# A two-layer transformer trunk on eight cores: attention's first scores moved into the last q/k piece, pooled products moved into attention's steps, moving sums in two parts

## The chip, the cores and the metric

The kernel runs on the 8 cores of one Trainium2 chip. Each core works on its own two context sequences of 256 tokens and its own sample of 1024 tokens; the cores exchange nothing. The metric is the device time of the slowest core, in microseconds, as the median of the runs.

## What is computed

Two layers, each with adaLN modulation, a mixer of three parallel groups, and a dense SwiGLU. Cut to what matters here:

```python
h = rms_norm(x, norm1_g[l]) * (1.0 + sc1) + sh1
p_pool, p_q, p_k, p_v, p_uv = jnp.split(h @ w_in[l], SPLITS, axis=-1)
pooled = multiscale_pool(p_pool)         # moving averages of 2, 4, 8, 16 tokens, less the token itself
y_a = jnp.einsum('blgc,gcd->blgd', pooled, w_pool[l]) * pool_scale[l]
q1, q2, k1, k2 = rope(q, k)              # axial rotation, for the 1024 sample tokens
p = softmax(q1 @ k1) - lam * softmax(q2 @ k2)
y_b = rms_norm(p @ v, subln_g[l]) * (1.0 - lam_init)
y_c = chunk_spatial_gating(p_uv, ...)    # gelu, layer norm, a 128x128 product for each chunk
x = x + g1 * (concat([y_a, y_b, y_c]) @ w_out[l])
x = x + g2 * ((silu(gate) * up) @ w_ffn_out[l])
```

The 1024 sample tokens attend to themselves and to 256 cached keys; the context sequences to themselves. The lambda of each layer is made of exponentials of sums over four small vectors.

## The kernel before, in words

All 1536 tokens of a core (features on partitions) stay in SBUF, as three tiles of 512: t = 0 is the context, t = 1 and 2 the sample. Weights stream through a ring of four slots (`RING`) in pieces of 256 columns, each issued by GpSimd when the last product of the slot's former piece is done. Every engine has a program written out by hand (`pe_program`, `act_program`, `dve_program`, `pool_program`, `sp_program`), and the order of the work is the order of that code. Engines wait for each other by semaphores. For the 8 banks of PSUM, `psum.take` gives what the bank's former owner must have done: a product waits until its bank is evicted. TensorE takes its instructions in order, so one product that waits for a bank holds up all that stand behind it.

One layer's mixer goes through these stages:

1. *The token loop* (t = 0, 1, 2): gelu input of the gating group (`sgv`, banks 6 and 7), two products of the pooling group (`("p1", l, 0, half, t)`, evicted by ScalarE into the padded buffer `PP`), four of the values (`v`, evicted by VectorE). Then six products `u`, evicted by ScalarE with a gelu (L1094), and the gate of tile 0. `next_bank()` deals banks 0 to 4 in turn for all of them. ScalarE's gelu of the gating input of tile t waits until VectorE has normalised that of tile t - 1 (`dve_vn`).
2. *The q/k pieces*, in the order 3, 1, 4, 2 (pieces 3 and 4 are keys, 1 and 2 queries). Each has six groups of 8 matmuls 128x128x512 (L516). ScalarE copies a group of t > 0 to `XB` (L948), TensorE multiplies that with a permutation (`rope`, banks 6 and 7), VectorE multiplies the group (L1239) and the permuted one (L1241) with cosines and sines, and GpSimd adds the two (L1631). The group's bank is free after L1239. In between stand the gates of tiles 1 and 2, and a chain that bounds the scores' exponents: `bound_sums`, `bound_max`, `bound_turn` (TensorE), `bound_prod` (VectorE, L1298 and L1301), `bound_root` (ScalarE), `bound_neg` (VectorE), `bound_spread` (TensorE, one matmul, L598), `bound_bias` (VectorE). Batch 0 (heads 0 and 1) is done in these pieces, batch 1 in attention.
3. *The pooling.* VectorE forms the moving sums by `shift_add` (L1244) of shifted copies of `PP`, and `pool_finish` scales the edges, divides and subtracts (L1257 to L1262). Half j = 0 (windows 2, 4) takes two shift-adds, j = 1 (windows 8, 16) four. All cover the 1584 padded columns at once: j = 0 behind the token loop, j = 1 scattered over the q/k pieces. After the last q/k group TensorE multiplies the pooled tiles by the 128x128 group weights (six matmuls, L717), and ScalarE evicts the six with a scale (L1108).
4. *Attention*: 88 steps g, grouped into 12 units of 10 or 2 steps (one head and one half of the queries, or one head of the context). Step g issues the two score products of step g + 2 (L612, L613, into banks 0, 1 or 2, 3), then the value products of step g (`pv`, L628, banks 4 to 6), of which some are held back at the start of a unit (`HOLD`, `PV_AT`). ScalarE does one exponential of 128x1024 for each step (L1024). Bank 7 is used in turn by whatever else TensorE has there: `bound_turn` (step 6) and `bound_spread` (step 12) of batch 1, the adaLN products of layer 0 (`ADA_MM`, `ADA_TURN`: from step 3 on), and the transposition of each unit's output. VectorE's work in this stage is a list sorted by step (`todo`); `unit_out` (L1375 to L1390) is its longest part.
5. *w_out*, then the feed-forward part.

The exponentials' destination `EB` lies over the buffers of the moving sums, so it can be written only when pooling is done.

## Time and profile before

| | us |
|---|---|
| median of 3 runs | 1340.94 (1339.89 to 1382.48) |
| the profiled execution, device time | 1338.25 |
| its span, slowest core (core 2) | 1336.7 |
| spans of the 8 cores | 1332.2 to 1336.7 |
| TensorE busy | 1206.8 (90%) |
| VectorE busy | 549.7 (41%) |
| ScalarE busy | 546.9 (41%) |
| GpSimd busy | 129.6 (10%) |

The span runs from the first to the last instruction of a core. Layer 0's token loop, q/k pieces and attention lie at about 70 to 131, 131 to 188 and 188 to 292 us from its start, layer 1's at 717 to 768, 768 to 827 and 827 to 926. In rows of the timeline the first two numbers are the start and the time of the merged instructions, "x" is their number, and the bracket is how long the engine had been idle before them and what ended that.

### The profile page before, as it was taken

What the parts mean: (1) busy time and instruction counts of PE and PEld (TensorE: products, weight loads), DVE (VectorE), ACT (ScalarE), POOL (GpSimd) and SP (SyncE); (2) the same over time, 40 slices, a digit from 0 to 9 for tenths busy, and PEclk for the clock granted to TensorE, in tenths of its full rate; (3) what the DMA queues carried; (4) which work ended last, traced back from release to release, by engine and by line L of the source; (5) the groups of instructions that cost most, each with busy time, mean ns of one, the idle gap of its engine ahead of it and who ended that gap; (6) DMA issues with size and microseconds to landing.
All of it is one profiled execution on the core that took longest, in us unless ns stands there. A gap on an engine that the chain in (4) does not pass through costs nothing.

```text
span 1336.7 us, 22075 instructions; the slowest of 8 cores (1332.2 to 1336.7 us)
## 1 busy us (share of the span) xinstructions
PE 1206.8 (90%) x7269; PEld 602.7 (45%) x7370; DVE 549.7 (41%) x983; ACT 546.9 (41%) x790; POOL 129.6 (10%) x199
## 2 busy tenths in 40 slices
PE   1389988899899999999988988888999999999995
PEld 0144445654344444444434544555444444444443
DVE  0246857755412222212244686675541111112345
ACT  1374589875511111101136457997561111111112
POOL 1100340000001111000001033000000000000000
PEclk9999999999999999999999998999999999999998
DMA  9933224350555757522225322000024322323215
GB/s 172 230 81 65 63 56 90 67 94 16 84 100 100 123 101 126 94 44 44 45 42 95 64 56 57 2 2 1 14 51 71 56 51 44 63 44 53 51 28 189
DMA packets 35241, 94.60 MB, mean 71 GB/s; under 512 B 5568, under 2 KB 9024, under 8 KB 35136
## 3 DMA queue, kind: packets, MB, share of 16 engines
q0 software_dynamic: 24336, 75.41, 33.5%
q1 hardware_dynamic: 10800, 17.78, 4.0%
q8 instruction: 67, 1.10, 0.3%
q14 instruction: 38, 0.31, 0.1%
HBM read 158.09 MB, written 10.49 MB: 126 GB/s over the span
## 4 chain that ended last, share of the span: by engine, by line
PE 76%; ACT 7%; DVE 5%; DMA 5%; issue 5%; SPq 1%; DVEq 0%; ACTq 0%; POOL 0%; POOLq 0%
PE PS L798 28%; PE PS L825 9%; PE PS L781 6%; PE PS L758 6%; PE PS L628 5%; PE PS L516 5%; ACT ARENA L1024 4%; DMA X<-xin 3%; PE PS L835 3%; PE PS L532 3%; PE PS L612 3%; PE PS L548 2%; PE PS L848 2%; PE PS L866 1%; DVE ARENA L1244 1%
## 5 line engine op out<-in xcount | busy, mean ns | idle before, releaser
L798 PE MATMUL PS<-HY,RING 128*128 128x512 bf16 x1690 | 374.3, 379 | 3.6 <-DVE ARENA L1442 1.2
L798 PEld LDWEIGHTS PS<-HY,RING 128*128 128x128 bf16 x1728 | 168.1, 98 | 202.2 <-issue 4.2
L1034 ACT ACTIVATE XB<-PS 128x512 bf16<-128x512 f32 x132 | 70.7, 597 | 370.8 <-PE PS L798 323.7
L1024 ACT ACTIVATE ARENA<-PS,NBA 128x1024 bf16<-128x1024 f32 x176 | 185.8, 1111 | 12.0 <-PE PS L613 11.4
L1442 DVE TENSOR_TENSOR ARENA<-PS,XB 128x512 bf16<-128x512 f32 x132 | 84.5, 685 | 245.1 <-PE PS L798 180.7
L902 ACT ACTIVATE SQ<-X 128x512 bf16<-128x512 f32 (+1 forms) x116 | 70.5, 620 | 245.0 <-DVE X L1435 178.5
L1435 DVE SCALAR_TENSOR_TENSOR X<-PS,MOD,X 128x512 f32<-128x512 f32 x90 | 67.5, 750 | 173.5 <-PE PS L835 127.9
L516 PE MATMUL PS<-HY,RING 128*128 128x512 bf16 x556 | 129.7, 379 | 7.8 <-DVE TMPF L1239 3.4
L825 PE MATMUL PS<-ARENA,RING 128*128 128x512 bf16 x564 | 125.6, 379 | 2.5 <-DVE ARENA L1442 1.4
L628 PE MATMUL PS<-ARENA 128*128 128x129 bf16 x1408 | 110.4, 224 | 0.3 <-ACT ARENA L1024 0.3
L628 PEld LDWEIGHTS PS<-ARENA 128*128 128x128 bf16 x1408 | 82.5, 99 | 36.3 <-issue 33.9
L781 PE MATMUL PS<-HY,RING 128*128 128x512 bf16 x376 | 85.2, 384 | 5.3 <-DMA RING<-w_ffn_in 4.9
L612 PE MATMUL PS<-ARENA 64*128 64x512 bf16 (+1 forms) x192 | 68.3, 370 | 23.0 <-ACT ARENA L1024 17.4
L825 PEld LDWEIGHTS PS<-ARENA,RING 128*128 128x128 bf16 x576 | 55.9, 98 | 71.1 <-issue 4.8
L516 PEld LDWEIGHTS PS<-HY,RING 128*128 128x128 bf16 x576 | 53.7, 97 | 63.5 <-issue 8.0
L916 ACT ACTIVATE HY<-TMPF,MOD,A 128x512 bf16<-128x512 f32 x92 | 69.1, 803 | 12.4 <-DVE TMPF L1200 10.3
L1676 POOL DMA_DIRECT2D RING<-w_ffn_in x44 | 23.3, 529 | 496.6 <-PE PS L798 237.3
L613 PE MATMUL PS<-ARENA 64*128 64x512 bf16 (+1 forms) x192 | 69.4, 375 | 0.0
L465 PE MATMUL PS<-SQ,ONES 128*128 128x512 bf16 x68 | 28.0, 424 | 38.1 <-ACT SQ L902 37.7
L781 PEld LDWEIGHTS PS<-HY,RING 128*128 128x128 bf16 x384 | 37.8, 99 | 51.6 <-issue 7.5
L1172 DVE COPY MROW<-PS 128x256 f32<-128x256 f32 x24 | 10.1, 422 | 112.9 <-PE PS L444 112.7
L758 PE MATMUL PS<-HY,RING 128*128 128x512 bf16 x190 | 56.0, 379 | 0.1
(162 smaller groups left out, 1227.9 us busy)
## 6 DMA issues: line engine op xcount, KB each, us to landing
RING<-w_ffn_in POOLq DMA_DIRECT2D x44, 512.0 KB, 5.7
RING<-w_ada POOLq DMA_DIRECT2D x20, 512.0 KB, 7.6
RING<-w_in POOLq DMA_DIRECT2D x18, 512.0 KB, 7.2
RING<-w_ffn_out POOLq DMA_DIRECT2D x16, 512.0 KB, 5.2
X<-xin SPq DMA_DIRECT2D x12, 512.0 KB, 27.4
STG<-w_ada POOLq DMA_DIRECT2D x12, 512.0 KB, 8.8
ARENA<-w_ada POOLq DMA_DIRECT2D x10, 512.0 KB, 11.9
RING<-w_out POOLq DMA_DIRECT2D x8, 512.0 KB, 6.0
```

The costliest lines, as they stand in the source:

```text
L516: ins = e.matmul(PS[:, bk, :], ring(pk)[:, k, col0:col0 + 128], HY[:, k, tile(t)], start=(k == 0), stop=(k == 7))
L612: e.matmul(PS[:, sbk, o0:o0 + w], KT[0:64, h, kcs], QT[0:64, h, qcs], start=True, stop=True)
L613: ins = e.matmul(PS[:, sbk + 1, o0:o0 + w], KT[64:128, h, kcs], QT[64:128, h, qcs], start=True, stop=True)
L628: ins = e.matmul(PS[:, O_BANK + b, (c % 3) * 129:(c % 3) * 129 + 129], EB[:, (g % 6) * 2 + br, blk * 128:(blk + 1) * 128], VT[:, ch, h, 0: ...
L758: ins = e.matmul(PS[:, bk, :], ring(pk)[:, k, m % 2 * 128:m % 2 * 128 + 128], mixed(k, t), start=(k == 0), stop=(k == 7))
L781: ins = e.matmul(PS[:, bk, :], ring(pk)[:, k, j % 2 * 128:j % 2 * 128 + 128], HY[:, k, tile(t)], start=(k == 0), stop=(k == 7))
L798: ins = e.matmul(PS[:, base + t, :], slot[:, k, jj * 128:jj * 128 + 128], HY[:, k, tile(t)], start=(k == 0), stop=(k == 7))
L825: ins = e.matmul(PS[:, banks[t], :], ring(pk)[:, k, m % 2 * 128:m % 2 * 128 + 128], ACTB[:, kk, tile(t)], start=(kk == 0), stop=False)
L902: e.activation(out=SQB[n % 4][:, 0:hi - lo], in_=X[:, m, lo:hi], func=AF.Square).then_inc(*act_sq.up((tag, t, m)))
L1024: e.activation(out=EB[:, eb:eb + 2, :], in_=PS[:, sbk:sbk + 2, :], func=AF.Exp, scale=0.125, bias=NBA[:, U["nb"]:U["nb"] + 1]).then_inc(*p ...
L1034: e.activation(out=XB[:, b, :], in_=PS[:, psum.bank(key), :], func=AF.Silu).then_inc(*psum.empty(key))
L1442: e.tensor_tensor(out=ACTB[:, j, tile(t)], in0=PS[:, psum.bank(key), :], in1=XB[:, len(ffn_done) % 3, :], op=ALU.mult).then_inc(*psum.empt ...
```

## The change

Five edits, in both layers:

- **Moving sums in two parts.** `pool` gets a part: part 0 covers the padded columns 0 to 544 (the context), part 1 the rest. Part 0 of half j = 0 is done in the token loop behind tile 0, part 0 of j = 1 behind tile 1, part 1 of j = 0 behind the token loop, and part 1 of j = 1 in six steps over the q/k pieces 3, 1 and 4. The zeros of the padding of layer 0 are written at the program's start.
- **Pooled products in attention.** The six matmuls stand in the steps 1, 3, 5, 16, 18 and 19, all in bank 7. VectorE evicts them (`ev_pooled`). The first adaLN pair of layer 0 moves from the steps 3 and 5 to 9 and 11, the second batch's bound from 6, 12 to 7, 13.
- **First scores early.** The six groups of piece 2 get the banks 0, 1, 2, 3, 4, 7 instead of the next five in turn. `scores(l, 0)` follows its fifth group and `scores(l, 1)` its sixth, and ScalarE does the exponentials 0 and 1 between its copies of the last two groups. `bound_spread` moves from behind the fourth group to behind the second, into bank 4. The sixteenth `rope` of a layer uses bank 6 instead of 7.
- **Value products held.** The first unit's are held by two steps, and at most one step in four catches up.
- **Lambda.** Its exponential comes after the six gelus instead of ahead of them, its last operations on VectorE behind the gate of tile 0.

The diff, cut to what the text speaks of:

```diff
+    PM_STEPS = (1, 3, 5, 16, 18, 19)
-    ADA_MM = dict(zip((3, 15, 27, 39, 51, 60, 70, 80), range(8, 24, 2)))
+    ADA_MM = dict(zip((9, 15, 27, 39, 51, 60, 70, 80), range(8, 24, 2)))
-    HOLD = {}
+    HOLD = {0: 2}
...
         while held and len(PV_AT[g]) < 2 and g >= held[0] + (HOLD[held[0]] if held[0] in HOLD else 0):
+            if len(PV_AT[g]) == 1:
+                if g - doubled < (4 if g < 10 else 1):
+                    break
+                doubled = g
...
-            bank = 6 + n % 2
+            bank = 6 if n % 16 == 15 else 6 + n % 2
...
+        def pooled_mm(l, j, t):
+            key = ("pm", l, j, t)
+            e.wait_ge(*dve_pool.at((l, j, min(t, 1), 1)))
+            for w in psum.take(key, 7):
+                e.wait_ge(*w)
+            e.matmul(PS[:, 7, :], WPBD[:, l * 2 + j, :], POOLED[:, j, tile(t)], start=True, stop=True)
...
-                        group(key, ("in", l, i), half * 128, t)
+                        group(key, ("in", l, i), half * 128, t, (0, 1, 2, 3, 4, 7)[n] if i == 2 else None)
+                        if i == 2 and n >= 4:
+                            scores(l, n - 4)
...
-                        if i == 2 and n == 3:
-                            bound_spread(l, 0, next_bank())
+                        if i == 2 and n == 1:
+                            bound_spread(l, 0, 4)
...
-            scores(l, 0)
-            scores(l, 1)
             for g in range(len(STEPS)):
...
+                if g in PM_AT:
+                    pooled_mm(l, *PM_AT[g])
-                if g == 6:
+                if g == 7:
                     bound_turn(l, 1, 7)
-                if g == 12:
+                if g == 13:
                     bound_spread(l, 1, 7)
...
                         ev_qk(l, i, half, t)
+                        if i == 2 and half == 1 and t > 0:
+                            exp(l, t - 1)
...
-                 e.activation(out=POOLED[:, j, tile(t)], in_=PS[:, psum.bank(key), :], func=AF.Copy,
...
+        def ev_pooled(l, j, t):
+            e.tensor_scalar(out=POOLED[:, j, tile(t)], in0=PS[:, 7, :], scalar1=SVT[:, 56 + 2 * l + j:57 + 2 * l + j], scalar2=None,
+                            op0=ALU.mult).then_inc(*psum.empty(key))
...
                 sgv_normed(l, t)
                 if l == 0 and t == 0:
                     norm(0, 1, 2, range(8))
+                if t < 2:
+                    for step in range(4 + 2 * t):
+                        pool(l, t, 0, step)
...
+                        if i == 1 and n == 2:
+                            pool(l, 1, 1, 1)
+                        if i == 4 and n == 0:
+                            pool(l, 1, 1, 3)
                         if i == 4 and n == 1:
-                            pool(l, 1, 3)
+                            pool(l, 1, 1, 4)
                         if i == 4 and n == 2:
                             bound_prod(l, 0)
+                            pool(l, 1, 1, 5)
                         if i == 4 and n == 3:
-                            pool(l, 1, 4)
                             bound_neg(l, 0)
-                            pool(l, 1, 5)
```

How the order changes, at three places. First TensorE in layer 1, from the last group of piece 4 to the first of piece 2 (L516 and L522 are the groups, PM the permutation of `rope`, HALF2 the bound's sums). Before:

```order
L516 MATMUL PS<-HY,RING 128x512 [waits ring_in2,bank_empty3,act_hy]
L516 MATMUL PS<-HY,RING 128x512 [waits act_hy] x7
L506 MATMUL PS<-XB,PM 128x512 [waits bank_empty6,act_ln]
L577 MATMUL PS<-HALF,SQ 128x2 [waits act_sq]
L577 MATMUL PS<-HALF,SQ 128x2 x3
L516 MATMUL PS<-HY,RING 128x512 [waits ring_in3,bank_empty4,act_hy]
L516 MATMUL PS<-HY,RING 128x512 [waits act_hy] x7
```

Now:

```order
L522 MATMUL PS<-HY,RING 128x512 [waits ring_in2,bank_empty0,act_hy]
L522 MATMUL PS<-HY,RING 128x512 [waits act_hy] x7
L512 MATMUL PS<-XB,PM 128x512 [waits bank_empty6,act_ln]
L583 MATMUL PS<-HALF,SQ 128x2 [waits act_sq]
L583 MATMUL PS<-HALF,SQ 128x2 x3
L522 MATMUL PS<-HY,RING 128x512 [waits ring_in3,bank_empty0,act_hy]
L522 MATMUL PS<-HY,RING 128x512 [waits act_hy] x7
```

Piece 2 now begins in bank 0 in both layers, and since the pooled products no longer take banks in turn, the turn stands elsewhere in layer 1: there the group just ahead of it has bank 0 as well.

Second VectorE in layer 0, in the token loop behind tile 0 (X,STG is the norm of tile 2, the CAST evicts the values of tile 1, BN_STATS to TMPF,GN normalise tile 1). Before:

```order
L1200 TENSOR_TENSOR TMPF<-X,STG 128x512 x8
L1359 CAST ARENA<-PS 128x4x128 x4
L1320 BN_STATS ST<-TMPF 128x6 x4
L1323 BN_AGGR ST<-ST 128x2 x4
L1331 TENSOR_SCALAR TMPF<-TMPF,ST 128x256 x4
L1334 TENSOR_TENSOR ARENA<-TMPF,GN 128x1024
```

Now:

```order
L1209 TENSOR_TENSOR TMPF<-X,STG 128x512 x8
L1253 TENSOR_TENSOR ARENA<-ARENA 128x543
L1253 TENSOR_TENSOR ARENA<-ARENA 64x541
L1268 TENSOR_TENSOR ARENA<-ARENA,EDGE 64x2x8 x2
L1275 SCALAR_TENSOR_TENSOR POOLED<-ARENA,INVW 64x512
L1268 TENSOR_TENSOR ARENA<-ARENA,EDGE 64x2x8 x2
L1275 SCALAR_TENSOR_TENSOR POOLED<-ARENA,INVW 64x512
L1374 CAST ARENA<-PS 128x4x128 x4
L1335 BN_STATS ST<-TMPF 128x6 x4
L1338 BN_AGGR ST<-ST 128x2 x4
L1346 TENSOR_SCALAR TMPF<-TMPF,ST 128x256 x4
```

Eight operations of the pooling now stand ahead of the values' evictions and of the normalisation of tile 1.

Third TensorE in layer 0's attention (L612 with L613, L620 with L621 are a pair of scores; SEL is the adaLN's second product, IDF,SQ the `bound_spread`). Before, the steps 11 to 13, from the last value products of step 11:

```order
L628 MATMUL PS<-ARENA 128x129 [waits bank_empty2]
L628 MATMUL PS<-ARENA 128x129 x7
L612 MATMUL PS<-ARENA 128x512 [waits bank_empty0]
L613 MATMUL PS<-ARENA 128x512
L598 MATMUL PS<-IDF,SQ 128x8 [waits bank_empty7,dve_nb]
L612 MATMUL PS<-ARENA 128x512 [waits bank_empty2]
L613 MATMUL PS<-ARENA 128x512
```

Now, the end of step 11 to step 14:

```order
L461 MATMUL PS<-SEL,MROW 128x4 [waits bank_empty7]
L461 MATMUL PS<-SEL,MROW 128x4
L620 MATMUL PS<-ARENA 128x512 [waits bank_empty0]
L621 MATMUL PS<-ARENA 128x512
L620 MATMUL PS<-ARENA 128x512 [waits bank_empty2]
L621 MATMUL PS<-ARENA 128x512
L604 MATMUL PS<-IDF,SQ 128x8 [waits bank_empty7,dve_nb]
L620 MATMUL PS<-ARENA 128x512 [waits bank_empty0]
```

`bound_spread` now follows the adaLN's second product by two steps in the same bank 7, where six steps and the `bound_turn` lay between them.

## Rows read from the trace of the kernel before

**Rows 1.** Busy time in one stretch of layer 0's attention (us, instructions)

```profile
215.00:290.00 75.00, 68.86 (x814) 44.97 (x813) 49.89 (x105) 69.32 (x77) 6.33 (x12) 1.00 0.47 84
```

**Rows 2.** Who TensorE waited for, 118 to 188 us: total, times, longest

```profile
PE PS L516 <- ACT ARENA L1094: 2.1, 1, 2.1
...
PE PS L516 <- DVE TMPF L1239: 1.3, 1, 1.3
```

**Rows 3.** The same for 755 to 827 us

```profile
PE PS L516 <- DVE TMPF L1239: 2.1, 2, 1.3
```

**Rows 4.** Timeline of VectorE, layer 0, token loop and pooling

```profile
103.17 1.28 DVE L1359 CAST ARENA<-PS 128x512 bf16<-128x512 f32 x2
...
126.51 3.70 DVE L1244 TENSOR_TENSOR ARENA<-ARENA 128x1583 f32<-128x1583 f32 x2
...
130.78 0.74 DVE L1260 SCALAR_TENSOR_TENSOR POOLED<-ARENA,INVW 64x512 bf16<-64x512 f32 x1
```

**Rows 5.** Timeline of ScalarE, layer 0, tile 2 of the token loop

```profile
112.30 1.28 ACT L984 ACT_TABLE_LOAD   x1 [2.90 <-DVE ARENA L1334]
...
114.52 1.08 ACT L929 ACTIVATE ARENA<-PS 128x512 f32<-128x512 f32 x2
```

**Rows 6.** Timeline of TensorE, layer 0, the values of tile 2

```profile
111.29 7.07 PE L532 MATMUL PS<-RING,HY 128*128 128x512 bf16 x32
```

**Rows 7.** Timeline of TensorE, layer 1, last group of piece 4, first of piece 2

```profile
807.03 1.89 PE L516 MATMUL PS<-HY,RING 128*128 128x512 bf16 x8
...
809.07 1.89 PE L516 MATMUL PS<-HY,RING 128*128 128x512 bf16 x7
```

**Rows 8.** Timeline of VectorE, layer 1, from the third rotation of piece 4

```profile
809.24 0.69 DVE L1241 TENSOR_TENSOR TMPF<-PS,ROPES 128x512 f32<-128x512 f32 x1 [0.54 <-PE PS L506]
809.85 0.40 DVE L1298 TENSOR_REDUCE NR<-PS 8x2 f32<-8x256 f32 x1
810.35 1.00 DVE L1301 TENSOR_TENSOR NR<-NR 8x1 f32<-8x1 f32 x1
811.28 0.67 DVE L1239 TENSOR_TENSOR TMPF<-PS,ROPEC 128x512 f32<-128x512 f32 x1
...
816.99 1.28 DVE L1262 SCALAR_TENSOR_TENSOR POOLED<-ARENA,INVW 64x1024 bf16<-64x1024 f32 x1
```

**Rows 9.** Timeline of TensorE: three long waits elsewhere

```profile
354.27 12.07 PE L781 MATMUL PS<-HY,RING 128*128 128x512 bf16 x47 [4.87 <-DMA RING<-w_ffn_in]
702.30 0.59 PE L478 MATMUL PS<-XB,ONES 128*128 128x512 bf16 x1 [4.25 <-DVE XB L1423]
716.83 0.38 PE L478 MATMUL PS<-XB,ONES 128*128 128x512 bf16 x1 [2.78 <-DVE XB L1423]
```

**Rows 10.** Busy time behind those waits; the clock is third from the end

```profile
354.00:358.00 4.00, 3.73 (x11) 1.38 (x12) 0.11 (x1) 0.00 (x0) 0.00 (x0) 0.57 0.00 0
...
718.00:720.00 2.00, 1.95 (x10) 0.93 (x10) 0.90 (x2) 1.89 (x3) 0.00 (x0) 1.00 1.01 168
```

**Rows 11.** Timeline of TensorE, the last q/k group of each layer

```profile
182.07 1.89 PE L516 MATMUL PS<-HY,RING 128*128 128x512 bf16 x8
...
819.99 1.89 PE L516 MATMUL PS<-HY,RING 128*128 128x512 bf16 x8
```

**Rows 12.** Timeline of ScalarE, start of attention in layer 0, then 1

```profile
185.56 3.58 ACT L1108 ACTIVATE POOLED<-PS,SVT 128x512 bf16<-128x512 f32 x6
189.19 3.12 ACT L1024 ACTIVATE ARENA<-PS,NBA 128x1024 bf16<-128x1024 f32 x3
192.69 1.11 ACT L1024 ACTIVATE ARENA<-PS,NBA 128x1024 bf16<-128x1024 f32 x1 [0.37 <-PE PS L613]
...
831.19 1.11 ACT L1024 ACTIVATE ARENA<-PS,NBA 128x1024 bf16<-128x1024 f32 x1 [0.37 <-PE PS L613]
```

**Rows 13.** Timelines of VectorE and ScalarE, layer 0's attention, steps 11 to 18

```profile
206.56 0.75 DVE L1390 SCALAR_TENSOR_TENSOR TMPF<-TMPF,LAM 128x512 f32<-128x512 f32 x1
...
210.31 1.11 ACT L1024 ACTIVATE ARENA<-PS,NBA 128x1024 bf16<-128x1024 f32 x1 [0.77 <-PE PS L613]
```

More of the change, by code:

```diff
@@ L396, in build @@
     PV_AT = []
-    held = []
+    held, doubled = [], 0
     for g, (U, kc) in enumerate(STEPS):
@@ L614, in scores @@
             ins.then_inc(*psum.fill(key))
+        def pooled_mm(l, j, t):
[3 more added lines that the diff above has]
+                e.wait_ge(*w)
+            e.matmul(PS[:, 7, :], WPBD[:, l * 2 + j, :], POOLED[:, j, tile(t)], start=True, stop=True).then_inc(*psum.fill(key))
         def pv(l, g):
@@ L708, in pe_program @@
                 rope(waiting.pop())
-            for j in range(2):
-                for t in range(NT):
-                    e.wait_ge(*dve_pool.at((l, j)))
-                    bk = next_bank()
-                    key = ("pm", l, j, t)
-                    for w in psum.take(key, bk):
-                        e.wait_ge(*w)
-                    e.matmul(PS[:, bk, :], WPBD[:, l * 2 + j, :], POOLED[:, j, tile(t)], start=True, stop=True
-                             ).then_inc(*psum.fill(key))
             while sums:
@@ L1265, in pool @@
-        def pool(l, j, step):
-            if j == 0 and step == 0:
-                shift_add(PA, PP[:, 0, :], 1, PADW, -1, 0)
-                shift_add(PB, PA, 2, PADW - 1, -1, 1, 64, 128)
+            if part == 0:
+                out, averaged, own = POOLED[p0:p1, j, 0:512].rearrange("p (s w) -> p s w", w=256), seqs(src, 0, 256), seqs(PJ, 0, 256)
+            else:
+                out, averaged, own = POOLED[p0:p1, j, 512:1536], src[:, 552:1576], PJ[:, 552:1576]
+            e.scalar_tensor_tensor(out=out, in0=averaged, scalar=INVW[p0:p1, j:j + 1], in1=own, op0=ALU.mult,
+                                   op1=ALU.subtract).then_inc(*dve_pool.up((l, j, part, half)))
@@ L1269, in pool @@
+        def pool(l, j, part, step):
+            lo, hi = ((0, 544), (544, PADW))[part]
+            if step == 0:
+                e.wait_ge(*pad_zero.at(l))
+                for t in ((0,), (1, 2))[part]:
+                    e.wait_ge(*psum.emptied(("p1", l, 0, j, t)))
+            if step == 0:
+                shift_add(PA, PP[:, j, :], lo + 1, hi, -1, 0)
             if j == 0 and step == 1:
-                pool_finish(l, 0, 0, PA)
-                pool_finish(l, 0, 1, PB)
-            if j == 1 and step == 0:
-                shift_add(PA, PP[:, 1, :], 1, PADW, -1, 0)
+                shift_add(PB, PA, lo + 2, hi - 1, -1, 1, 64, 128)
@@ L1274, in pool @@
             if j == 1 and step == 1:
[L1275 removed]
+                shift_add(PB, PA, lo + 2, hi - 1, -1, 1)
             if j == 1 and step == 2:
[L1277 removed]
+                shift_add(PA, PB, lo + 4, hi - 3, -2, 2)
             if j == 1 and step == 3:
[L1279 to L1283 removed]
+                shift_add(PB, PA, lo + 8, hi - 7, -4, 4, 64, 128)
@@ L1285, in bound_max @@
+            if step == (2, 4)[j]:
+                pool_finish(l, j, 0, part, PA)
+            if step == (3, 5)[j]:
+                pool_finish(l, j, 1, part, PB)
         def bound_max(l, batch):
```

86 lines of the change are left out of this document (42 added, 44 removed).

## The prediction

> **What bounds the kernel now.** I read the busy times first, then who TensorE waits for in the stages that the change touches, then the timelines of the engines there. In attention ScalarE and TensorE are nearly even (69.3 and 68.9 of 75 us [rows 1]), but the chain is ScalarE's: three exponentials take 3.12 us [rows 12], 1.04 each, and ScalarE stops only where a score is late (0.77 us [rows 13]). So what brings the first exponential forward counts in full, and what holds TensorE counts where its lead of two steps is used up. In the token loop and the q/k pieces TensorE is the bound, with few waits: in layer 0 2.1 us for the gelus and 1.3 for VectorE's rotation [rows 2], in layer 1 2.1 for VectorE [rows 3]. Elsewhere nothing is edited, and what is there starts relative to the products ahead of it, so a shift passes to the end whole. All working is against the profiled execution, 1338.25 us (its span 1336.7 and 1.55 around it). The median of the runs is 2.69 above it; I add that at the end.
>
> **1. Attention starts earlier (gain).** Before, the last q/k group ends 1.73 after its start at 182.07, at 183.80 (8 matmuls of 0.216, as 32 take 7.07 less the tail [rows 6]; the row's 1.89 includes the modelled tail) [rows 11]. Then come six pooled products, ScalarE's six evictions (3.58 us), and the exponentials from 189.19; the fourth runs at 192.69 [rows 12], 8.9 us after the group. In layer 1 that is 831.19 - 821.72 = 9.5. Now exponential 0 runs while TensorE does the last group and ends about 0.4 after it. Behind it ScalarE has the last copy and its square, 1.2 together (an estimate from the evictions' 0.60 each), then exponentials 1 and 2 (2.1), and the fourth follows 3.8 after the group's end (the sum is 3.7, and 0.1 for a semaphore). Gain 5.1 in layer 0, 5.7 in layer 1. The row 831.19 is in layer 1 the first of four waits of about 0.4 for scores; with the early lead I take half of them as gone, 0.7. What is late next: the third score pair waits for exponential 0 and for TensorE's last bound sums, and is done in time. The two pairs of scores between the groups cost TensorE 0.2 ahead of the last group, in both layers.
>
> **2. Token loop, layer 0 (loss).** Part 0 of j = 0 stands ahead of the values' evictions. By 3.70 for two shift-adds of 1583 columns [rows 4], about 1.04 ns a column and 0.2 fixed, one of 543 costs 0.77; with 0.74 for each closing operation on 512 columns [rows 4], edges and the waits between dependent steps it is 3.7 in all. VectorE is busy from 103.17 on [rows 4], so all of it is passed to the normalisation of tile 1, for which ScalarE waits at 112.30; behind that stand a table load and a gelu, and the pooling groups' evictions at 114.52 [rows 5]. They move to 118.2, the first of them ends at 118.8. The fourth of the value groups needs just that bank and wants to start at about 116.5 (three quarters of 7.07 behind 111.29) [rows 6]: a wait of 2.3. Part 0 of j = 1 (four shift-adds, 5.6) then delays tile 2's normalisation, and with it the gelus: the sixth u group starts 0.65 later than before although the 2.1 of [rows 2], partly the lambda's place, is gone from there. Part 1 of j = 0 ends about 1.9 later, so the gate's evictions, and with them the banks of piece 3, are late: 1.1 more. The 1.3 of [rows 2] at piece 1 goes, as the shift-add ahead of it is 1039 columns instead of two of 1583 and 1581. Sum +0.5; bounds -1.5 (all of the delay lies in idle time) and +2.5 (the waits add up and nothing is given back).
>
> **3. Token loop and pieces 3 and 1, layer 1 (gain).** Here VectorE is idle between the values' evictions, so part 0 costs the tile's chain 0.5 and 1.2, all of it inside ScalarE's and TensorE's slack, and VectorE reaches the gate 1.5 earlier. The rotation's 2.1 [rows 3] and a wait of 0.3 at the gate go: -2.4. Bounds -2.4 and 0.
>
> **4. Piece 2 in fixed banks (loss).** In layer 1 the last group of piece 4 and the first of piece 2 both have bank 0. The second can start when VectorE has done the cosine product (L1239) of the first. Before it VectorE has, from 809.24: the third rotation's sine product, the bound's two small operations (done at 811.3, the 1.00 of L1301 being beside GpSimd's addition) [rows 8], then now `pool_finish` of 1024 columns, 0.35 for edges and their wait and 1.28, and the cosine product, 0.67 [rows 8]. That ends at 813.55; the group wants to start at 809.07 [rows 7]: 4.5 idle. Behind it 0.7 comes back (a wait for a copy, and `bound_spread` in another place): +3.8 with the 0.2 of scores in it. After waits of 4.87 and 4.25 the matmuls run at half clock at first, 1.2 GHz: 0.57 granted over 354 to 358, and after 2.78 at full clock [rows 9, 10]. 47 matmuls in 12.07 where 48 take 10.4 is 1.7 more. I take 1.5 here. In layer 0 the banks differ, but `bound_spread` has moved ahead of the third group, and the bound is ready only when VectorE has been through the same list and the sine product: TensorE waits 1.5, of which 0.5 comes back: +1.0, and 0.2 for the scores. Bounds for the two layers together: 1.5 (VectorE gets through sooner) and 8.
>
> By the Trainium skill, page "TensorE: Matmul & The Clock Gate", section "What's actually happening", the throttled clock is the default and activity releases it. The two long gaps here agree, the one of 2.78 shows that a gap alone need not do it. By the rule taken strictly the sparse first steps of attention would stay slow too, which is the third rival.
>
> **5. Bank 7 in attention (loss).** Six products of 0.22 are added to TensorE in each layer. In the steps 1, 3 and 5 it has room, as the value products are held; at 16, 18 and 19 it runs behind its backlog from the unit's start (ScalarE waits 0.77 there in layer 0 [rows 13]), so they count: 0.4. VectorE's evictions (0.75 each by the like of L1390 [rows 13]) hide in its idle third [rows 1], but each holds bank 7. In layer 0 the adaLN's second product at step 11 is evicted only behind `unit_out` of unit 1, whose last operation runs at 206.56 to 207.3 [rows 13]; so `bound_spread` at step 13, due at about 206.9, waits to 207.7, and the scores of step 14, the value products and the adaLN pair behind it too: 1.0. Sum: 1.4 in layer 0, 0.3 in layer 1 (no adaLN there). Bounds: 0, and 3 in layer 0 with 1 in layer 1.
>
> Costed at nothing: the early zeros (0.3 us of GpSimd before its first transfer, hidden by the wait for x at the start), the adaLN pair's later start (its step 9 falls where step 3 fell, so the ring is freed at the same time), the lambda's exponential (it needs a table load of its own, 1.28 [rows 5], between the gelus and piece 3, where ScalarE has about 1.3 us of room; without that, up to 1.3).
>
> **Sum.** Layer 0: -5.1 + 0.5 + 1.0 + 0.2 + 1.4 = -2.0. Layer 1: -5.7 - 0.7 - 2.4 + 3.8 + 1.5 + 0.3 = -3.2. Together -5.2: 1333.1 for the profiled execution, 1335.7 for the median.
>
> **Rivals.**
> *The early start counts in full.* If VectorE is through its list sooner than I have it, the wait at bank 0 falls below the 4.25 after which the clock was low, and the delay in layer 0's token loop lies in idle time: -1.5 for the clock, -1.5 for the bank, -2 for the loop: 1330.5. For it: my 4.5 is a sum of six small times. Against: five of the six have rows.
> *Slower than before: bank 7 becomes a chain.* Place: layer 0's attention, steps 9 to 25. TensorE waits in order at adaLN (9, 11), `bound_spread` (13), adaLN (15), pooled (16), adaLN (17), pooled (18, 19), transposition (20), each for the eviction of the one before; if VectorE is inside `unit_out` (about 2.5 us) or the squares at three of them more, each costs up to 2.4, +7, and ScalarE has no room to get it back [rows 1]. With the rest as forecast that is 1343. It decides from about 5 us of such waits. Against: most neighbours are two steps, 2 us, apart.
> *TensorE's clock at attention's start.* The held value products leave TensorE about a third busy in the steps 0 to 2. If it then runs at half clock through the first eight steps in both layers, a step costs it about 1.5 (twice the busy part) instead of ScalarE's 1.04, some 2 us a layer more than now: 1339.5. It is the skill's rule as a mechanism of this kernel. For it: something of the kind is there now (the 0.37 waits [rows 12]). Against: the stretch without any matmul is shorter than before.
> *The early exponentials bring nothing*, because ScalarE's copies for the last rotations come later by as much: against it is that the copies hold only the last two rotations, and the fourth exponential needs none of them. With 4 of the 10.8 lost: 1340.
>
> **How the numbers follow.** Chances: forecast 0.5, full gain 0.2, clock 0.13, nothing from the early exponentials 0.07, slower 0.1. The range goes from below the full gain, 1329, to above the clock's case and most of the last but one, 1341. A difference of 2% (27 us) is about what a measurement of this kernel can tell from no change; all cases lie within it, so faster by over 2% 0.01, within 2% 0.98, slower by over 2% 0.01.
>
> **What would show it.** In the changed profile: exponential 0 on ScalarE ahead of the last copy; the fourth exponential within 4.5 us of the last group; a wait of TensorE's L522 for VectorE's cosine product of 4 to 5 us at the start of layer 1's last piece, with a low clock behind it, and one of 1 to 2 at `bound_spread` in layer 0; a wait of about 2 at the fourth value group of layer 0's tile 2; no wait for the rotation in piece 1. I am wrong if attention's 88 steps themselves get longer by over 3 us in a layer, or if the wait at bank 0 is under 2.

## The result, and the profile after

| | kernel before | changed kernel |
|---|---|---|
| median | 1340.41 us (4 runs) | 1348.49 us (1347.91 to 1348.93) |
| ratio | | 1.0068, 95% interval 1.0055 to 1.0082 |
| profiled execution: device time, slowest core's span | 1338.25, 1336.7 (core 2) | 1348.93, 1347.4 (core 4) |
| mean of the 8 cores' spans, profiled execution | 1334.0 | 1341.6 |

Forecast were 1335.7 us and a range of 1329 to 1341. The kernel became slower by 0.7%, so the sign was wrong and the time lies outside the range. It is less than 2%, but clear of no change. Some executions of any of these kernels run disturbed, with a lower clock on some cores, so ratios are over undisturbed executions only, each against the kernel before on the same chip, and where few of those were had or they scattered, the interval is wide.

The first view is that of the cores (span, mean granted TensorE clock):

```profile
core 2: 1337.7 us, clock 0.990
core 3: 1341.2 us, clock 0.989
core 4: 1347.4 us, clock 0.983
core 5: 1343.9 us, clock 0.984
core 6: 1336.9 us, clock 0.992
```

All cores do the same work, and their spans differ by 10.5 us where they differed by 4.5 before. The span follows the clock. So I read stages as medians over the eight cores, and core 4 (the slowest) beside core 6 (the fastest). The stages: to the first gating product; token loop to the first gate product; q/k pieces to the last group's end; from there to the fourth exponential; to exponential 20; to the last (87); then the rest of layer 0. Worked out from the traces:

```
medians, us  start  loop piec  e3   e20   e87  | ffn   | loop piec  e3   e20   e87  rest
before        68.9  61.1 52.9  8.7  20.2  77.6 | 419.8 | 56.5 54.4  9.3  19.1  74.0 411.7
changed       71.0  62.9 54.3  3.9  23.7  79.0 | 420.7 | 56.4 58.8  3.9  18.8  75.2 411.6
change        +2.1  +1.8 +1.4 -4.8  +3.5  +1.4 |  +0.9 | -0.1 +4.4 -5.4  -0.3  +1.2  -0.1
```

The change row adds up to +6.0; the mean over the cores is +7.6, as medians leave out the cores that lost most to the clock, and the slowest core is +10.7. Stages trade with each other core by core: loop and pieces of layer 0, added for each core first, have medians of 113.6 and 117.6.

**The early start came as forecast.** ScalarE's timeline, core 4, layer 0, the answer to [rows 12]:

```profile
187.83 1.09 ACT L1036 ACTIVATE ARENA<-PS,NBA 128x1024 bf16<-128x1024 f32 x1
188.82 0.59 ACT L958 ACTIVATE XB<-PS 128x512 bf16<-128x512 f32 x1
...
190.09 1.10 ACT L1036 ACTIVATE ARENA<-PS,NBA 128x1024 bf16<-128x1024 f32 x1
191.55 3.12 ACT L1036 ACTIVATE ARENA<-PS,NBA 128x1024 bf16<-128x1024 f32 x3 [0.36 <-PE PS L621]
195.05 1.11 ACT L1036 ACTIVATE ARENA<-PS,NBA 128x1024 bf16<-128x1024 f32 x1 [0.37 <-PE PS L621]
```

Exponential 0 runs ahead of the last copy. The row of three begins with exponential 2, so the fourth starts 1.04 behind 191.55, at 192.6: 3.9 after the end of the last group's last matmul in the trace, on all eight cores (8.7 before by the same measure; forecast 3.8).

**The waits are where they were forecast, and longer.** Who TensorE waited for on core 4, at 71 to 136, 131 to 189, 189 to 222 and 771 to 838 us:

```profile
PE PS L538 <- ACT ARENA L939: 2.7, 1, 2.7
...
PE PS L604 <- DVE SQ L1321: 2.2, 1, 2.2
...
PE PS L604 <- DVE MOD L1187: 1.5, 1, 1.5
PE PS L512 <- DVE TMPF L1250: 1.0, 1, 1.0
...
PE PS L461 <- DVE MROW L1181: 0.6, 1, 0.6
...
PE PS L522 <- DVE TMPF L1248: 5.4, 1, 5.4
```

In order: the fourth value group of tile 2 (forecast 2.3), layer 0's `bound_spread` (1.5), the `bound_spread` of attention's step 13 (0.8), the last rotation (none), the adaLN's second product (none), and the bank 0 of layer 1's piece 2 (4.5).

**Behind them the clock falls, on some cores.** TensorE's timeline, core 4, at the first and the last of these:

```profile
120.59 3.49 PE L538 MATMUL PS<-RING,HY 128*128 128x512 bf16 x8 [2.70 <-ACT ARENA L939]
...
821.36 2.29 PE L522 MATMUL PS<-HY,RING 128*128 128x512 bf16 x5 [5.44 <-DVE TMPF L1248]
```

Eight matmuls take 3.49 where they take 1.89 at full clock. Now busy time by stretch on core 4; the granted clock is third from the end:

```profile
121.00:124.00 3.00, 3.00 (x9) 1.08 (x8) 2.73 (x7) 0.00 (x0) 0.00 (x0) 0.52 0.00 0
...
192.00:198.00 6.00, 4.88 (x35) 3.19 (x36) 1.50 (x2) 4.74 (x5) 1.44 (x2) 0.51 0.49 79
209.00:216.00 7.00, 6.10 (x55) 4.26 (x55) 3.44 (x7) 3.65 (x4) 0.00 (x0) 0.51 0.78 121
...
820.00:825.00 5.00, 3.42 (x8) 1.39 (x10) 1.07 (x2) 0.48 (x3) 0.00 (x0) 0.52 0.00 0
```

and the same two stretches of layer 0's attention on core 6:

```profile
192.00:198.00 6.00, 5.38 (x62) 3.40 (x62) 2.13 (x3) 5.88 (x7) 1.20 (x2) 1.00 0.53 90
207.00:214.00 7.00, 6.70 (x88) 4.72 (x89) 4.17 (x8) 5.47 (x8) 1.06 (x2) 1.00 0.89 137
```

Core 4 is at 1.2 GHz (0.51) and issues 35 and 55 matmuls where core 6 at 2.4 GHz issues 62 and 88. Both had the same waits of 1.5 and 0.5 ahead of the second stretch. On core 6 (core 4 has 0.56, 1.49, 0.23 and 0.72):

```profile
204.46 0.58 PE L461 MATMUL PS<-SEL,MROW 128*128 128x4 f32 x4 [0.54 <-DVE MROW L1181]
207.07 0.20 PE L604 MATMUL PS<-IDF,SQ 8*128 8x8 f32 x1 [1.50 <-DVE MOD L1187]
212.74 0.58 PE L461 MATMUL PS<-SEL,MROW 128*128 128x4 f32 x4 [0.23 <-DVE POOLED L1380]
217.41 0.63 PE L660 MATMUL PS<-IDF,TMPF 128*128 128x128 f32 x4 [0.72 <-DVE TMPF L1426]
```

From exponential 3 to 20 core 6 takes 21.5 us, the cores 0, 4 and 5 take 26.7 to 26.8, and the kernel before 20.2. The last of these rows is a wait that I had not seen coming: the transposition of step 20 (L660) waits for VectorE's `unit_scale` (L1426). VectorE, core 4:

```profile
220.00 0.75 DVE L1380 TENSOR_SCALAR POOLED<-PS,SVT 128x512 bf16<-128x512 f32 x1 [0.93 <-PE PS L630]
221.39 0.75 DVE L1380 TENSOR_SCALAR POOLED<-PS,SVT 128x512 bf16<-128x512 f32 x1 [0.63 <-PE PS L630]
222.06 1.28 DVE L1426 TENSOR_TENSOR TMPF<-TMPF,RZ 128x512 f32<-128x512 f32 x2
```

The two evictions of the products at 18 and 19 stand ahead of it, and exponential 23 follows 22 after 2.2 us instead of 1.1, in both layers.

### The profile page after: what moved, and what is told of

It is laid out like the page before. It is cut to its first block, busy times and chain, and to the rows that moved or that the text cites. A ratio compares the mean times of both kernels' runs of the same rounds, so it can differ in the third digit from the quotient of the medians.

```text
span 1347.4 us, 22133 instructions; the slowest of 8 cores (1336.9 to 1347.4 us)
## 1 busy us (share of the span) xinstructions
PE 1210.7 (90%) x7265; PEld 603.8 (45%) x7370; DVE 560.0 (42%) x1015; ACT 539.8 (40%) x778; POOL 129.3 (10%) x199
## 4 chain that ended last, share of the span: by engine, by line
PE 77%; ACT 6%; DMA 5%; issue 5%; DVE 5%; SPq 1%; DVEq 0%; ACTq 0%; POOL 0%; POOLq 0%
PE PS L808 28%; PE PS L835 9%; PE PS L522 7%; PE PS L644 6%; PE PS L791 6%; PE PS L768 5%; DMA X<-xin 4%; PE PS L845 3%; PE PS L620 3%; ACT ARENA L1036 3%; PE PS L538 2%; PE PS L858 2%; PE PS L876 1%; PE PS L554 1%; PE PS L450 1%
## 5 line engine op out<-in xcount | busy, mean ns | idle before, releaser
L1456 DVE SCALAR_TENSOR_TENSOR X<-PS,MOD,X 128x512 f32<-128x512 f32 x90 | 67.5, 749 | 174.3 <-PE PS L845 129.0
L522 PE MATMUL PS<-HY,RING 128*128 128x512 bf16 x556 | 132.3, 384 | 8.4 <-DVE TMPF L1248 6.0
L620 PE MATMUL PS<-ARENA 64*128 64x512 bf16 (+1 forms) x192 | 68.4, 372 | 16.9 <-ACT ARENA L1036 13.9
L522 PEld LDWEIGHTS PS<-HY,RING 128*128 128x128 bf16 x576 | 54.1, 98 | 65.7 <-issue 11.3
L621 PE MATMUL PS<-ARENA 64*128 64x512 bf16 (+1 forms) x192 | 69.3, 376 | 0.0
```

Of the source, the lines that this page charges most:

```text
L522: ins = e.matmul(PS[:, bk, :], ring(pk)[:, k, col0:col0 + 128], HY[:, k, tile(t)], start=(k == 0), stop=(k == 7))
L620: e.matmul(PS[:, sbk, o0:o0 + w], KT[0:64, h, kcs], QT[0:64, h, qcs], start=True, stop=True)
L621: ins = e.matmul(PS[:, sbk + 1, o0:o0 + w], KT[64:128, h, kcs], QT[64:128, h, qcs], start=True, stop=True)
```

## The experiments

Theory 1 was: each wait of TensorE costs its length, on some cores a stretch at low clock behind it as well, and the prices add. Its rivals were that VectorE is late in any case and waits only move, or that the added products themselves are what attention has no room for.

**Other banks for layer 1's piece 2.**

```diff
-    (0, 1, 2, 3, 4, 7)[n] if i == 2 else None
+    ((0, 1, 2, 3, 4, 7), (1, 2, 3, 0, 4, 7))[l][n] if i == 2 else None
```

> The changed kernel, but in layer 1 piece 2 takes the banks 1, 2, 3, 0, 4, 7 instead of 0, 1, 2, 3, 4, 7. Theory 1 (each wait of TensorE costs its length, and some of the cores also run at low clock behind it): the wait of 5.4 us at the first group of piece 2 and the low clock behind it (1.6) go, about 1.5 of it comes back at the bound's product or a rotation: 1348.5 - 5.5 = 1343. Rival (VectorE's list is what is late, and the wait only moves to the next rotation or score): 1347.5 to 1349.

Measured: 1343.52, ratio 1.0030 (1.0019 to 1.0042). Layer 1's pieces take 54.1 us instead of 58.8. Theory 1 holds: the time moved by 5.1 (the mean of the eight spans by 3.0, the rest is in which core is slowest). There is a second finding. TensorE at that place, and who it waits for at 771 to 838:

```profile
814.06 1.89 PE L522 MATMUL PS<-HY,RING 128*128 128x512 bf16 x8
815.78 0.38 PE L512 MATMUL PS<-XB,PM 128*128 128x512 bf16 x1
816.00 0.24 PE L583 MATMUL PS<-HALF,SQ 128*128 128x2 bf16 x4
816.10 1.89 PE L522 MATMUL PS<-HY,RING 128*128 128x512 bf16 x8
```

```profile
PE PS L604 <- DVE SQ L1321: 2.2, 1, 2.2
```

The groups follow each other without a gap, and now layer 1 too waits 2.2 us at `bound_spread`: the longer wait had covered it. With that wait came a slower start of layer 1's attention: from exponential 3 to 7 it takes 5.5 us or more on all eight cores, where the changed kernel takes 4.2 on seven; from 3 to 20 20.2 instead of 18.8.

**`bound_spread` behind the third group of piece 2, both layers.**

```diff
-                        if i == 2 and n == 1:
+                        if i == 2 and n == 2:
                             bound_spread(l, 0, 4)
```

> The changed kernel, but bound_spread behind the third group of piece 2 instead of the second, in both layers. Theory 1: layer 0's wait of 2.2 us goes, and on the cores that run at low clock behind it 1.7 more: 1348.5 - 2.5 = 1346. Rival (the bound is late for exponential 0 too, so the wait moves there): 1348.5.

Measured: 1344.3, ratio 1.0040 (1.0025 to 1.0055); layer 0's pieces 52.5 us instead of 54.3 (the longest of the eight cores 52.9 instead of 56.6), layer 1's unchanged at 58.8. Loop and pieces together fall from 117.6 to 114.7, and the start of attention gets shorter too: from exponential 3 to 20 it takes 22.8 to 23.0 on all eight cores, where the changed kernel has 21.5 to 26.8. TensorE's clock over the first steps, core 4 (0.51 in the changed kernel):

```profile
192.00:198.00 6.00, 6.00 (x79) 4.10 (x80) 1.84 (x4) 5.80 (x8) 0.00 (x0) 1.00 0.53 90
```

It is 1.00 there on seven of the eight cores, and on two in the changed kernel. So behind the wait of 2.2 cores fell to half clock for a time, right there (1, 2 and 3), some 12 us later in attention (0, 2 to 5, in part 7), and on core 6 not at all. Its price was about 3.8 us in all; the rival fell.

**Part 0 of both halves out of layer 0's token loop.**

```diff
-                if t < 2:
+                if t < 2 and l == 1:
                     for step in range(4 + 2 * t):
                         pool(l, t, 0, step)
             if l == 0:
                 lam_sums()
+                for step in range(4):
+                    pool(0, 0, 0, step)
```

and the six steps of j = 1 in pairs over the pieces 3 and 1.

> The changed kernel, but in layer 0 part 0 of both halves of the pooling is done behind the token loop and in the pieces 3 and 1, not in the token loop. Theory 1: the wait of 2.7 at the fourth value group and the low clock behind it (1.7) go, the gelu wait of 2.05 and some of the rotation waits (1.2) of the kernel before are back: 1348.5 - 1.5 = 1347, with no low clock at 120 us. Rival (the delay lies in idle time and only the start of the program is late): 1348.5.

Measured: ratio 1.0124 (1.0110 to 1.0138), 1356.5: both expectations missed, by 8 and 9.5 us. The token loop falls to 58.1 us, but the pieces rise from 54.3 to 67.5. Who TensorE waits for there:

```profile
PE PS L583 <- DVE NB L1304: 4.3, 1, 4.3
PE PS L522 <- DVE TMPF L1248: 3.5, 3, 2.2
PE PS L522 <- DVE RSTD L1359: 2.8, 1, 2.8
```

VectorE has next to no room in layer 0's pieces: in the changed kernel it is busy for 40 of the 46 us from 129 to 175 (core 0). Of the about 9.4 us of work put there, 8.4 are lost over loop and pieces together (+13.2 - 4.8). The token loop was the better place for part 0.

**Part 0 of j = 0 behind tile 1 instead of tile 0, layer 0.**

```diff
-                if t < 2:
+                if l == 0 and t == 1:
+                    for step in range(4):
+                        pool(0, 0, 0, step)
+                if t == 1 or (l, t) == (1, 0):
                     for step in range(4 + 2 * t):
                         pool(l, t, 0, step)
```

> The changed kernel, but in layer 0 part 0 of half j = 0 stands behind tile 1 in the token loop, ahead of that of j = 1, and not behind tile 0. Theory 1 (the price in the token loop is the wait at the fourth value group and the clock behind it): token loop 61 us instead of 63, 1346.5. Rival (VectorE is the bound of layer 0 from tile 0 to piece 1, so only its whole work counts): token loop and pieces together as now, 1348.5.

Measured: ratio 1.0057 (1.0045 to 1.0069), token loop 62.3 and pieces 56.2 against 62.9 and 54.3. The wait of 2.7 is gone, but another stands in its place (a group of the token loop waits for VectorE's values' eviction), so the rival holds: only VectorE's whole work counts. (Added for each core first, loop and pieces have a median of 118.2, and 117.6 in the changed kernel.)

```profile
PE PS L522 <- DVE ARENA L1374: 1.9, 1, 1.9
```

**The lambda's place alone, on the kernel before.** The exponential behind the gelus, the last operations behind the gate, as in the change.

> The kernel before with one edit: the lambda's exponential behind the six gelus, its last operations on VectorE behind the gate of tile 0. Theory A (the wait of 2.1 us of the sixth u group was the exponential's, with the low clock behind it on some cores): token loop of layer 0 58 to 59 us instead of 61, of which 1 is lost again at the gate, as VectorE comes there no earlier: 1340.5 - 1.5 = 1339. Theory B (VectorE sets the pieces 3 and 1 of layer 0, so all of it is lost again there): 1340.5.

Measured: ratio 0.9992 (0.9983 to 1.0000). Token loop 58.3 instead of 61.1, pieces 54.4 instead of 52.9. So of the 2.8 us that the lambda's place gives in the loop, 1.5 are lost at the gate and in the pieces. The time, -1.1 us, is between the two theories, and its interval holds both. With it, part 0 in the token loop costs 62.9 - 58.3 = 4.6 us, not the 2.3 of one wait.

**The first adaLN pair back at the steps 3 and 5, pooled products 2 and 3 at 8 and 9.**

```diff
-    PM_STEPS = (1, 3, 5, 16, 18, 19)
-    ADA_MM = dict(zip((9, ...
-    ADA_TURN = dict(zip((11, ...
+    PM_STEPS = (1, 8, 9, 16, 18, 19)
+    ADA_MM = dict(zip((3, ...
+    ADA_TURN = dict(zip((5, ...
```

> The changed kernel, but the first adaLN pair of layer 0's attention is back at the steps 3 and 5 and the second and third pooled product at 8 and 9. Theory 1 (bank 7 is a chain in the steps 9 to 20): the waits of 0.5 and 1.5 ahead of bound_spread and the low clock behind them in layer 0's attention go: 1348.5 - 3.5 = 1345. Rival (the added products themselves are what attention has no room for): 1348 to 1349, with the waits moved to the steps 8 and 9.

Measured: ratio 1.0057 (1.0042 to 1.0071), 1346.4. The steps 14, 16, 17 and 18 of layer 0 are as in the kernel before, and 0.9 and 0.5 more than there stand at 19 and 20, with the products at 16, 18 and 19. The gain in time is 1.5 to 2, about half of what was expected, and not clear of noise, as the two intervals overlap; the steps show it: bank 7 is a chain in the steps 14 to 18, and the three late products have a price of their own.

**The three late products elsewhere**, first at 25, 30 and 37:

> The changed kernel, but the last three pooled products at the steps 25, 30 and 37 instead of 16, 18 and 19, in both layers. Theory 1 (VectorE's evictions of the products at 18 and 19 stand ahead of unit_scale, and the transposition at step 20 waits for that): step 22 to 23 falls from 2.2 us back to about 1.1 in both layers, and some 0.5 of the steps 16 to 18 of layer 0 goes: 1348.5 - 3 = 1345.5. Rival (TensorE has no room for the products at any step): 1348 to 1349, with the loss spread over the steps 25 to 39.

Measured: ratio 1.0084 (1.0037 to 1.0130), so the expected gain is not there. Step 23 is back at 1.1 in both layers, but from exponential 20 to 87 it takes 84.2 and 79.1 us instead of 79.0 and 75.2. TensorE in layer 1, at the product of step 25, core 2:

```profile
867.59 0.38 PE L630 MATMUL PS<-POOLED,WPBD 128*128 128x512 bf16 x1 [2.58 <-DVE HY L1432]
```

The transposition of step 22 has bank 7, and its eviction (`unit_y`, 23.5 in VectorE's list) stands behind two `unit_out`. Neither theory had this: the steps 25 and 37 have the same fault as the ones that they replace. Then at 30, 42 and 54, the adaLN pair left at 9 and 11:

> The changed kernel, but the last three pooled products at the steps 30, 42 and 54 instead of 16, 18 and 19 (the adaLN pair stays at 9 and 11). Theory 1 (what a product in bank 7 costs is set by what stands ahead of its bank's eviction on VectorE, and at 30, 42 and 54 nothing does): the step to exponential 23 is back at about 1.1 in both layers, steps 28 and 40 stay as in the kernel before (they rose by 1.7 with products at 25 and 37), the steps 14 and 17 of layer 0 keep the adaLN pair's part: 1348.5 - 3.5 = 1345. Rival (attention has no room for three more products wherever they stand): 1348 or more.

The expected 1345 was not measured: the ratio is 1.0131 (1.0029 to 1.0233), with six cores of the profile at 1335.5 to 1344.5 us and two at 1357, at a mean clock of 0.962 and 0.964. The stages say more: exponential 20 to 87 takes 78.1 and 74.0 us (77.6 and 74.0 in the kernel before), and layer 0's steps up to 20 stay at 23.8. So in these later steps the places were the loss, not the products. Ahead of step 20 there are three losses: the adaLN pair's in the steps 14 to 18 (still here, gone with the pair at 3 and 5), the late products' at 19 and 20 (gone here, still there), and the low clock in the steps 5 to 7, which neither edit changed and which went with `bound_spread`.

**The padding's zeros.** In the changed kernel back in their old place:

> The changed kernel, but layer 0's zeros of the padding are written where they were before. Theory A (the zeros ahead of GpSimd's first transfers delay the start): the first gating product starts at 69 us instead of 71 to 72, and the time is 1348.5 - 2 = 1346.5. Theory B (the start differs from one load of the program to the next, by the order in which transfers of eight cores meet): 1348.5, and the first gating product at 71 to 72 as now.

and, on the kernel before, at the start of GpSimd's program:

> The kernel before with one edit: layer 0's zeros of the padding at the start of GpSimd's program, ahead of its first transfers. Theory A (they delay the start): the first gating product starts at 71 us instead of 69, and the time is 1340.5 + 2 = 1342.5. Theory B (the 2 us belong to something else in the changed kernel): 1340.5, start at 69.

Measured: 1.0026 (0.9992 to 1.0059) against 1.0068 of the changed kernel, and 1.0003 (0.9992 to 1.0014). The first gating product starts, as a median of the cores, at 69.0 and 71.3 us. Over all profiles it is 68.9, 69.0, 69.3 and 70.4 with the zeros late, and 70.2 to 71.9 in twelve with the zeros early. So theory A holds for the start, though the two groups of profiles touch. For the time it is not shown: on the kernel before the early zeros cost 0.4 us (-1.1 to 1.9) and not 2, and in the changed kernel the two intervals overlap. The cores' starts differ by 2 to 3 us among themselves.

**Without the early scores and exponentials.** Both pairs of scores behind the last bound sums, both exponentials behind the last copy.

> The changed kernel without the early scores and exponentials: both pairs of scores stand behind the last bound sums, and ScalarE does the exponentials 0 and 1 behind its last copy. Theory 1 (what is brought forward counts in full): from the end of the last q/k group to the fourth exponential 5.7 us instead of 3.9 in both layers, less 0.2 a layer for the scores between the groups: 1348.5 + 3.3 = 1352. Rival (early exponentials bring nothing, the copies come later by as much): 1348.5. A third case, by what banks and spread showed: a smaller price where TensorE is then less often at low clock in the first steps, 1350.

Measured: ratio 1.0082 (1.0050 to 1.0114); from the last group to the fourth exponential 6.0 and 5.9 us instead of 3.9 and 3.9. The gain of term 1 splits into 2.7 to 3.4 us by the six evictions taken off ScalarE and 2.0 by the early exponentials, in each layer. Against that the pieces are 0.5 shorter in each layer, and layer 1 takes 1.7 more from exponential 3 to 20. The slowest core's time rose by about 2 us by the ratios (expected 3.3), whose intervals overlap, the mean of the spans by 4.6.

**Repairs together.** First the banks, `bound_spread`, the adaLN pair at 3 and 5, and products at 1, 25, 30, 37, 49 and 54:

> The changed kernel with the banks of layer 1's piece 2, bound_spread behind the third group, the first adaLN pair at the steps 3 and 5, and the pooled products at 1, 25, 30, 37, 49 and 54. Theory 1 (the waits are independent, and their prices add): 1348.5 - 5 (banks) - 4.2 (bound_spread) - 2.1 (adaLN pair) - 2.5 (the transposition at step 20) = 1335, faster than the kernel before by 5. Rival (the slowest of eight cores is always one with some stretches at low clock, so gains overlap): 1339 to 1340.

Measured: ratio 1.0130 (1.0028 to 1.0232), from executions of 1350 to 1369 us: slower than the change, where 1335 was expected. The expected -2.5 for the late products was the wrong sign, as above (88.9 and 83.9 us from exponential 20 to 87); but layer 0's exponentials 3 to 20 take 19.9 us, less than the 20.2 of the kernel before. Then with the products at 1, 8, 9, 30, 42 and 54, and the zeros late:

> The changed kernel with four repairs: the zeros where they were, other banks for layer 1's piece 2, bound_spread behind the third group, the first adaLN pair at the steps 3 and 5 with the pooled products at 1, 8, 9, 30, 42 and 54. Theory 1 (each wait has its price and they add): 1348.5 - 2 (zeros) - 5 (banks) - 4.2 (bound_spread) - 3.5 (bank 7 and unit_scale) - 2.4 (step 23 in both layers) = 1331.4. Rival (gains overlap in the slowest core): 1336. By stages: attention's steps 20 to 87 at 77.8 and 74.1 us.

Measured: 1334.3 us, ratio 0.9939 (0.9927 to 0.9952): 0.6% faster than the kernel before, 1.3% faster than the change. 0.9939 of 1340.4 is 1332.2 (1330.6 to 1334.0), within 1 us of the expected sum of 1331.4, and the rival's 1336 is excluded. That fits prices that add; it does not show it term by term, as only the banks, `bound_spread` and the adaLN pair were priced alone (5.1, 3.8 and 1.5 of 17), and the zeros' 2 is in the sum without being clear in a time. Its stages:

```
medians, us  start  loop piec  e3   e20   e87  | ffn   | loop piec  e3   e20   e87  rest
repaired      70.4  63.0 52.4  3.9  20.3  77.9 | 420.6 | 56.9 52.9  4.0  19.2  74.0 412.1
```

What TensorE still waits for in layer 0's token loop and in attention's first steps, core 1:

```profile
PE PS L538 <- ACT ARENA L939: 2.7, 1, 2.7
...
PE PS L620 <- ACT ARENA L1036: 2.6, 4, 1.0
```

The second is the right kind: TensorE waits for the exponentials, ScalarE's bound, and for nothing in bank 7. The granted clock is 1.00 over the stretches where core 4 of the changed kernel had 0.51, here on core 1, and from 192 to 216 on all eight:

```profile
188.00:198.00 10.00, 9.17 (x115) 6.06 (x116) 2.74 (x10) 9.14 (x10) 3.30 (x5) 1.00 0.55 91
198.00:216.00 18.00, 16.96 (x193) 10.58 (x190) 14.01 (x33) 16.78 (x20) 1.05 (x2) 1.00 0.63 94
```

**The changed kernel again.**

> The changed kernel again, with its own profile, beside the kernel before on the same chip. If its loss belongs to the kernel and not to the first load: ratio 1.005 to 1.008, the first gating product at 71 us, the stages as in the first profile.

Measured: 1.0033 (0.9973 to 1.0094). The interval holds the first ratio and no change too. Its profiled execution took 1374.7 us, with six cores late from the feed-forward part of layer 0 on; up to there the stages are as in the first profile (start 70.2, loop 63.0, pieces 54.3, exponential 20 after 23.6 us). So the stages repeat, and the time alone would not settle it.

## Why the prediction was wrong, by its own steps

Two terms failed most, both losses at the right place and too small: bank 7 in attention (term 5, 1.7 for both layers, about 5 measured) and `bound_spread` in layer 0 (in term 4, 1.2 with the scores, about 3.8 measured). One of the prediction's own signs of being wrong came: attention's steps behind exponential 3 got longer by 4.9 us in layer 0, where over 3 was the bound.

1. *The early start.* Right: -5.1 and -5.7 forecast, -4.8 and -5.4 measured, the fourth exponential 3.9 after the group (3.8). The further 0.7 in layer 1's first steps was 0.3. `b_noearly` shows which part does what.
2. *Token loop, layer 0.* Right in place, mis-sized: the eight operations took 3.9 us (3.7) and the wait was 2.70 (2.3), but the clock behind it was costed at nothing on the ground of one row, full clock behind 2.78 us [rows 9, 10]. Here six of the eight cores fell to half clock behind 2.7, for 1.6 us in the loop. Over loop and pieces together that was not the loss: the cores 2 and 3, which did not fall here, fell behind `bound_spread` and took 117.9 and 118.0; 0, 4, 5 and 6 fell only here and took 117.1 to 117.3. With `bound_spread` moved the two stages take 114.7, 1.1 more than in the kernel before, and this term had +0.5. By the table's medians they are +3.2 together; terms 2 and 4 gave them +1.7.
3. *Layer 1's rotations.* Their waits are gone, as forecast, but of the 2.4 hardly anything was seen, since the next waits stood in its place. With banks and `bound_spread` repaired, layer 1's pieces are 1.5 us shorter than before, 52.9, and the loop 0.4 longer.
4. *Piece 2 in fixed banks.* Right in place and mechanism. The wait was 5.44 instead of 4.5, in part because VectorE came to the third rotation's sine product 0.7 us after the group was due and not 0.2 as in the row used; with the clock this cost 5.1 in the time, and 5.3 was forecast. What was mis-sized is `bound_spread`: a wait of 2.2 instead of 1.5, and half clock, right behind it on three cores and in attention's first steps on five, which the sum had at nothing; and in layer 1 it was not foreseen at all. Together with 3, layer 1 came to +4.3 against +2.9.
5. *Bank 7 in attention.* This is the term that failed most: 1.4 and 0.3 forecast; attention behind exponential 3 came to +4.9 and +1.2, of which 0.8 in layer 0 went with `bound_spread`. The wait behind `unit_out` is there (1.50 for 0.8), and with it came 0.5 at the adaLN's second product, the clock in the steps 15 to 18 on five cores, and the late `unit_scale` at step 20. The sentence that VectorE's evictions "hide in its idle third" looked at a share over the stage; an eviction of 0.75 us delays whatever stands behind it in the list, and one such operation, `unit_scale`, is waited for by TensorE a step later. The rival "bank 7 becomes a chain", which named place and steps and had 0.1, came in part: it gave +7 with all else as forecast, and half of that came. It asked for 5 us of waits on the bank; they were about 2.3 (0.6, 1.5 and 0.2), and the rest came by the clock and by `unit_scale`, which it did not name. That the median of the time, 1348.5, lies beyond even this rival's 1343 is by the other terms.
6. *Costed at nothing.* The early zeros cost about 2 us at the start, of which the time of the kernel before showed 0.4. I had looked at the GpSimd time (0.27 us, the start of its first transfer moves from 1.55 to 1.67) and not at what the order of transfers makes of it. The lambda's place, also costed at nothing apart from the gelu wait, gave 2.8 and lost 1.5.
7. *The metric.* The sum was made for one core. The time is the slowest of eight, and with more waits there are more places at which a core can fall to half clock: the mean span rose by 7.6 us, the slowest by 10.7.

Of the -5.2 us forecast for the sum, the distance to +8.1 is: attention +4.4 (3.5 and 0.9), the start +2.1, layer 0's loop and pieces +1.5, layer 1's +1.4, term 1 +1.0, the feed-forward part of layer 0 +0.9 (there the clock is low behind the long wait for weights for longer than before, for a reason that I did not test), which leaves 2.0. (The slowest core's span is 5.7 above the median of the spans, and was 3.2 above it before.)

The clock rival had 0.13 and expected low clock through the first eight steps in both layers. It came in part, in layer 0: 0.51 over 192 to 198 on core 4, 1.00 on core 6, and the kernel before has 0.57 over 190 to 194 at the same place (core 2). From exponential 3 to 7 the cores take 4.2, 5.6 or 6.8 us. But the reason that it gave, TensorE's few products in the steps 0 to 2, is not enough: with those unchanged and `bound_spread` moved the clock is 1.00 on seven cores, and layer 1 had 4.2 on seven cores until its own `bound_spread` had to wait. By the Trainium skill, page "TensorE: Matmul & The Clock Gate", section "What's actually happening", activity releases the clock; the trace agrees in that the falls stand behind waits or in sparse steps, and shows besides that of eight cores with the same gaps some fall and some do not.

## What to carry to other kernels

An operation that is hidden by its engine's share of idle time is not yet hidden: look which operation stands behind it in that engine's order and who waits for that one, and, for a product, what stands ahead of its bank's eviction. When instructions leave a rotation of banks, check at every stage border that two neighbours have not come to the same bank. Cost a wait of TensorE with the clock behind it on some cores, which can fall stages later, and the time of several cores as that of the unluckiest.

## What the runs showed of the hardware

- A wait can be paid for in clock well behind it: with a wait of 2.2 us that ended at 178 to 180 us, the clock over 192 to 198 was 1.00 on two cores of eight, and without that wait on seven; where a wait of 2.2 came to layer 1, exponential 3 to 7 went from 4.2 us on seven cores to 5.5 or more on eight.
- With equal waits the cores of one execution differ in clock: 1.2 GHz against 2.4 over seven us of attention behind waits of 1.5 and 0.5, and a mean of 0.983 against 0.992 for spans of 1347.4 and 1336.9. A wait of 2.7 was followed by half clock on six cores of eight, where one of 2.78 in the kernel before was not [rows 9, 10], on any of the four cores that had it at that length.
- Four small memsets ahead of GpSimd's first transfer brought the first two chunks of x about 1.5 us earlier (ScalarE's first squares at 15.9 instead of 17.5, medians of the cores; over all sixteen profiles 15.9 to 16.3 against 17.1 to 17.5) and the last pair 2.1 later (59.7 instead of 57.6; 59.0 to 60.6 against 57.6 to 59.1), with about the same bytes moved by 60 us (11.6 to 11.9 MB against 11.7 to 12.1). Why so small a shift changes the order of the transfers was not settled.
